# The MLP's first product with tokens on partitions: weights as the moving operand, squares transposed back

## The chip, the cores and the metric

The kernel runs on one core of a Trainium2 chip. The metric is device time in microseconds (us), lower is better. Three timed runs of the kernel before gave 1779.45, 1779.96 and 1781.57 us.

## The reference, cut to what matters

The program computes two blocks over 256 tokens of width 2048: two layers of a mixed attention block, then a Fourier mixing block with an MLP. Only the MLP is touched:

```python
def sqrelu_mlp(h, w1, w2):
    return jnp.square(jax.nn.relu(h @ w1)) @ w2
```

Here `h` is 256 x 2048, `w1` is 2048 x 8192 and `w2` is 8192 x 2048, all in float32.

## The kernel before, in words

**Arithmetic.** Every float32 operand is split into a high part and a rest, both of type fp32r. A product then takes three TensorE matmuls: high by high, rest by high, high by rest. ScalarE makes the high part of a weight slice (`split_hi`, L349, tile `whi`) and VectorE the rest (`split_lo`, L356, tile `wlo`).

**Steps.** The work is cut into steps. One step is half a loaded weight unit: 128 x 1024 weights, that is two k-tiles of 512 columns. The MLP has four quarters `q` of 2048 hidden features. A quarter has 64 steps `s`, in eight groups of eight steps; `n = s // 8`. Groups 0 to 3 compute 512 hidden features each (first product, sum over 2048 inputs). Groups 4 to 7 multiply the quarter's 2048 hidden features into 512 output columns each (second product).

**First product before** (`pair_half`, L395). Weights stand still and activations move: for each k-tile and each 128 columns of weights, one matmul takes `whi` against `H[:, :, k, :]`, 512 columns wide (high and rest of the activations side by side), and one takes `wlo` against `Hhi`, 256 wide. That is 16 matmuls a step, 6144 moving columns. The result has hidden features on partitions and fills four PSUM banks a group; groups use banks 0 to 3 and 4 to 7 in turn.

**After a group** (ScalarE L828 to L833, VectorE L1204 to L1215), at the iterations s = 8, 16, 24, 32: ScalarE copies the half that holds the cross terms (`cross`), VectorE adds it (`pre`), then multiplies max(pre, 0) by pre (`sqr`); ScalarE copies to `Yhi`, VectorE subtracts to `Ylo`. `Yhi` and `Ylo` are the operands of the second product.

**Second product** (`tm_half`, L381, the same before and after). Activations stand still and weights move, tokens come out on partitions: 12 matmuls a step, each 512 columns wide, 6144 moving columns. A group fills two banks, `pair[n - 4]`.

**Order of the engines.** Each engine runs a written list. In iteration s ScalarE first splits the weights of step s + 3 (`AHEAD` = 3); `whi` has four buffers, so this waits until step s - 1 is done:

```python
            if step >= HIR:
                act.wait_ge(half_used, step - HIR + 1)
```

VectorE in iteration s makes the rest of step s + 3, then, where one is due, adds one 128 x 1024 unit of a modulation product to `modacc` (`mod_unit`, L895, its operand `modw` comes by DMA), then does the work after a group. Modulation units are due in the MLP at s = 10 to 20 of quarter 0 and s = 10 to 25 of quarter 1. Their column sums (`mod_sums`) go to TensorE at s = 37 of both quarters, into bank 7.

**Start of the MLP.** Sixteen transposed tiles of `X` fill all eight banks. `x2_pair` turns them into `Hhi` and `Hlo` two at a time, in VectorE, ScalarE, VectorE (`vtmp` L1163, L810, L1168). TensorE may write a bank once its tiles are in `vtmp`: before, group 0 waits for eight of them (`x2_val`), and step s for `x2_lo` of 2s + 2. Three pairs are made ahead of the loop, the others in the iterations s = 0 to 4, each behind the weight split of its iteration.

Of the kernel before, what the change touches and what calls it, by code (L numbers as in the profile page):

```python
# [5 lines left out]
F32 = mybir.dt.float32  # L6
# [7 lines left out]
P = 128  # L14
# [173 lines left out]
def build_program(nc, x, memt, positions, small, w_in, w_uq, w_ukv, w_mk, w_mv, w_o, post_g,  # L188
# [3 lines left out]
    with ctx:  # L192
        origin = nc.sbuf_base + (-nc.sbuf_base) % 64

        def at(name, shape, kb, dt=F32):
            return nc.alloc_sbuf_tensor_at(name, shape, dt, offset=origin + int(kb * 1024))
# [51 lines left out]
        pq = at("pq", [P, 2, 2, SEQ], 48)  # L248
        mix = at("mix", [P, 2, 2, SEQ], 52)
        rowb = [at(f"rowb{i}", [P, D], A + 44 + 8 * i) for i in range(2)]  # L250
        cross = at("cross", [P, CT, SEQ], A + 4)
        pre = at("pre", [P, CT, SEQ], A + 28)
        sqr = at("sqr", [P, CT, SEQ], A + 32)
        vtmp = at("vtmp", [P, 4, SEQ], A + 36)
        fin = at("fin", [P, MT, D], A + 36)
        modw = [at(f"modw{i}", [P, 1024], A + 61 + 4 * i) for i in range(MRING)]
# [31 lines left out]
        def bank(g):  # L288
# [28 lines left out]
            "csx_ready", "ab_ps", "ab_out", "ab_val", "f_ps", "f_pq", "f_mix", "f_hi", "f_lo"))  # L317
        x2_T, x2_rot, x2_row, x2_rowed, x2_val, x2_hi, x2_lo = map(sem, (
            "x2_T", "x2_rot", "x2_row", "x2_rowed", "x2_val", "x2_hi", "x2_lo"))
        m_cross, m_pre, m_sq, m_hi, m_lo = map(sem, ("m_cross", "m_pre", "m_sq", "m_hi", "m_lo"))  # L320
        fin_step, stored = sem("fin_step"), sem("stored")

        def flat(ap):
# [38 lines left out]
        def halves(step, width, nk):  # L362
            n = nk * width
            hi = whi[step % HIR][:, 0:n].rearrange("p (k n) -> p k n", n=width)
            lo = wlo[step // 2 % RAW][:, (step % 2) * n:(step % 2) * n + n].rearrange("p (k n) -> p k n", n=width)
            return hi, lo
# [14 lines left out]
        def tm_half(step, ps, act_in, k0, nk, first, last, width):  # L381

            hi, lo = halves(step, width, nk)
            ah, al = act_in
            for kk in range(nk):
                k = k0 + kk
                for t in range(MT):
                    o = ps[:, t * 512:t * 512 + width]
                    tok = slice(t * P, (t + 1) * P)
                    mm(o, ah[:, k, tok], hi[:, kk, :], first and kk == 0, False)  # L390
                    mm(o, ah[:, k, tok], lo[:, kk, :], False, False)
                    w = mm(o, al[:, k, tok], hi[:, kk, :], False, last and kk == nk - 1)
            return w

        def pair_half(step, b0, k0, nk, first, last):  # L395


            hi, lo = halves(step, 512, nk)
            for kk in range(nk):
                k = k0 + kk  # L400
                for t in range(4):
                    cols = slice(t * P, (t + 1) * P)
                    mm(banks[:, b0 + t, :], hi[:, kk, cols], H[:, :, k, :], first and kk == 0, False)
                    w = mm(banks[:, b0 + t, 0:SEQ], lo[:, kk, cols], Hhi[:, k, :], False, last and kk == nk - 1)
            return w

        def ukv_half(step, ps, k, first, last):
# [172 lines left out]
        def _(act):  # L580
# [239 lines left out]
            for q in range(4):  # L820
                base = ML_H + 64 * q
                for s in range(64):
                    if base + s + AHEAD < END_H:
                        split_hi(act, base + s + AHEAD)
                    if q == 0 and 2 * (s + AHEAD) < KT:
                        x2_round(2 * (s + AHEAD))
                        x2_round(2 * (s + AHEAD) + 1)
                    if s in (8, 16, 24, 32):  # L828
                        j = s // 8 - 1
                        act.wait_ge(half_used, base + s)  # L830
                        nc.scalar.activation(cross[:, :, :], banks[:, 4 * (j % 2):4 * (j % 2) + 4, SEQ:], ACT.Copy).then_inc(m_cross, 1)
                        act.wait_ge(m_sq, 4 * q + j + 1)
                        nc.scalar.activation(Yhi[:, 4 * j:4 * j + 4, :], sqr[:, :, :], ACT.Copy).then_inc(m_hi, 1)  # L833
                    if q == 2 and s == 40:
                        act.wait_ge(r_T, 2)
                        nc.scalar.activation(rows[1][:, :], M[3][0:KT, 0:P], ACT.Copy).then_inc(rows_ready, 1)
                    if q == 3 and s in (41, 49, 57):
                        whole_squares(s // 8 - 5)
# [3 lines left out]
        def _(dve):  # L842
# [346 lines left out]
            for q in range(4):  # L1189
                base = ML_H + 64 * q  # L1190
                for s in range(65):
                    if s < 64 and base + s + AHEAD < END_H:
                        split_lo(dve, base + s + AHEAD)
                    if q == 0 and 2 * (s + AHEAD) < KT:
                        x2_pair(2 * (s + AHEAD))
                    if s < 64:
                        mod_added(base + s)
                        mod_step(base + s)
                    if q == 2 and s == 2:
                        dve.wait_ge(mod_out, 12)  # L1200
                        tt(R[:, KT:], mod(5), ng(3), ALU.mult).then_inc(r_ready, 1)
                    if q == 3 and s in (42, 50, 58):
                        final_gain(s // 8 - 5)
                    if s in (8, 16, 24, 32):  # L1204
                        j = s // 8 - 1
                        n = 4 * q + j + 1
                        dve.wait_ge(m_cross, n)
                        tt(pre[:, :, :], banks[:, 4 * (j % 2):4 * (j % 2) + 4, 0:SEQ], cross[:, :, :], ALU.add).then_inc(m_pre, 1)
                        dve.wait_ge(m_pre, n)

                        nc.vector.scalar_tensor_tensor(flat(sqr[:, :, :]), flat(pre[:, :, :]), 0.0, flat(pre[:, :, :]),  # L1211
                                                       ALU.max, ALU.mult).then_inc(m_sq, 1)
                        dve.wait_ge(m_hi, n)
                        tt(Ylo[:, 4 * j:4 * j + 4, :], sqr[:, :, :], Yhi[:, 4 * j:4 * j + 4, :].bitcast(F32),
                           ALU.subtract).then_inc(m_lo, 1)  # L1215
                    if s in (40, 48, 56, 64):
                        j = s // 8 - 5
                        dve.wait_ge(half_used, base + s)
                        part = otok[:, :, j * 512:(j + 1) * 512]
                        mine = pair[j].rearrange("p (t n) -> p t n", t=MT)  # L1220
                        if q == 0:
                            nc.vector.tensor_copy(part, mine).then_inc(acc_dve, 1)
                        else:
                            dve.wait_ge(acc_dve, DVE1 + 4 * q)
                            tt(part, mine, part, ALU.add).then_inc(acc_dve, 1)
# [11 lines left out]
        def _(pe):  # L1237
# [218 lines left out]
            for q in range(4):  # L1456
                for s in range(64):
                    n = s // 8
                    step = ML_H + 64 * q + s
                    if step in MOD_SUM:  # L1460
                        pe.wait_ge(m_pre, 4 * q + 4)
                        mod_sums(step)
                    if q == 2 and s == 38:
                        pe.wait_ge(m_pre, 4 * q + 4)
                        pe.wait_ge(r_ready, 2)
                        nc.tensor.transpose(M[3][0:KT, 0:P], R[:, KT:], ident[:, :]).then_inc(r_T, 1)
                    if s % 8 == 0:

                        if n < 2:
                            if q:  # L1470
                                pe.wait_ge(acc_dve, DVE1 + 4 * (q - 1) + 2 * n + 2)
                            else:
                                pe.wait_ge(x2_val, 8 * n + 8)
                        elif n < 4:
                            pe.wait_ge(m_pre, 4 * q + n - 1)
                        else:
                            pe.wait_ge(m_pre, 4 * q + (3 if n < 6 else 4))
                    if q < 2 and n == 7 and s % 8 == 0:
                        sums_read(step)
                    if q == 2 and n == 7 and s % 8 == 0:  # L1480
                        pe.wait_ge(rows_ready, 2)
                    if q == 0 and n < 1:
                        pe.wait_ge(x2_lo, 2 * s + 2)
                    if n == 4:
                        pe.wait_ge(m_lo, 4 * q + (s - 32) // 2 + 1)
                    pe.wait_ge(lo_ready, step + 1)
                    k0 = 2 * (s % 8)
                    if n < 4:
                        w = pair_half(step, 4 * (n % 2), k0, 2, k0 == 0, k0 == 14)
                    else:  # L1490
                        w = tm_half(step, pair[n - 4], (Yhi, Ylo), k0, 2, k0 == 0, k0 == 14, 512)
                    w.then_inc(half_used, 1)
# [44 lines left out]
```

## Time and profile before

| what | value |
|---|---|
| median of three runs | 1779.96 us |
| the profiled execution, its own time | 1779.79 us |
| its span (first to last instruction) | 1778.0 us |
| TensorE matmul busy | 1707.7 us, 96% |
| VectorE busy | 1169.4 us, 66% |
| ScalarE busy | 833.7 us, 47% |
| mean granted TensorE clock | 0.987 of 2.4 GHz |
| DMA | 408.29 MB, mean 230 GB/s |

An engine's busy time counts instructions that overlap in its pipeline once. The time of a matmul in the trace contains its way through the array, so the spacing of starts, not the duration of one, is what a matmul costs in a row of them. The granted clock has two levels here, 1.0 (2.4 GHz) and 0.5 (1.2 GHz). In brackets at the end of a row stands how long the engine had been idle before it and what ended that.

### The profile page before, as it was taken

To read this page: it belongs to the slowest core of one execution; us is meant where nothing else is said; L and a number is where in the kernel's file an instruction comes from. 1 tells how busy PE (TensorE), PEld (TensorE's weight loads), DVE (VectorE), ACT (ScalarE), POOL (GpSimd) and SP (SyncE) were. 2 spreads that over 40 slices of the span, in tenths; PEclk is the share of its full clock that TensorE was granted. 3 is DMA by queue.
4 is the path that set the end of the run, shared out by engine and by line. 5 is a ranking of instruction groups with operands and counts; after the bars stand their busy time and mean duration, and the time that the engine had idled before them with its cause. 6 is when DMAs were issued, how large, how long until landed. Compare 5 with 4: busy or idle time off the path is not lost.

```text
span 1778.0 us, 24585 instructions
## 1 busy us (share of the span) xinstructions
PE 1707.7 (96%) x10182; PEld 1526.7 (86%) x10182; DVE 1169.4 (66%) x1243; ACT 833.7 (47%) x1134; POOL 22.4 (1%) x35
## 2 busy tenths in 40 slices
PE   5999999999999999999979969999999999999997
PEld 5899999988889999998878858888888888888885
DVE  6677756687777866677748868644774455445554
ACT  5556545444655645544444444433443344334442
POOL 0010000000100000000000000000000000000000
PEclk9999999999999999999989989999999999999999
DMA  7587656698667857688837828656875555566553
GB/s 267 180 314 282 238 180 242 219 344 311 213 219 272 316 188 248 208 297 283 302 107 264 318 93 316 193 182 194 298 248 190 189 189 189 190 213 190 189 190 118
DMA packets 184927, 408.29 MB, mean 230 GB/s; under 512 B 8912, under 2 KB 21488, under 8 KB 184048
## 3 DMA queue, kind: packets, MB, share of 16 engines
q1 hardware_dynamic: 183808, 406.40, 66.6%
q8 instruction: 81, 1.33, 0.3%
q10 hardware_dynamic: 1008, 0.32, 0.1%
q14 instruction: 30, 0.25, 0.0%
HBM read 404.58 MB, written 2.11 MB: 229 GB/s over the span
## 4 chain that ended last, share of the span: by engine, by line
PE 89%; DVE 4%; DMA 4%; ACT 1%; issue 1%; POOL 0%; SPq 0%; DVEq 0%; ACTq 0%; POOLq 0%
PE banks L360 88%; DMA modw<-in_w_mod 3%; DVE modacc L895 1%; DVE wlo L356 1%; PE banks L1313 1%; DVE X L870 1%; DMA ropev<-in_rope_c 0%; ACT junk L583 0%; PE banks L1276 0%; ACT whi L349 0%; POOL sc L551 0%; DVE otok L844 0%; ACT junk L590 0%; DVE X L1233 0%; DVE sqr L1211 0%
## 5 line engine op out<-in xcount | busy, mean ns | idle before, releaser
L356 DVE TENSOR_TENSOR wlo<-raw,whi 128x1024 fp32r<-128x1024 f32 (+3 forms) x576 | 682.7, 1191 | 484.7 <-ACT whi L349 483.3
L349 ACT ACTIVATE whi<-raw 128x1024 fp32r<-128x1024 f32 (+3 forms) x576 | 590.5, 1031 | 735.7 <-PE banks L360 693.9
L360 PE MATMUL banks<-H,whi 128*128 128x256 f32 (+1 forms) x3072 | 744.4, 326 | 12.7 <-DVE vtmp L1163 7.7
L360 PE MATMUL banks<-H,wlo 128*128 128x256 f32 x2048 | 579.5, 283 | 0.0
L360 PEld LDWEIGHTS banks<-H,whi 128*128 128x128 f32 x3072 | 516.1, 191 | 63.2 <-DVE vtmp L1163 8.0
L360 PE MATMUL banks<-whi,Y 128*128 128x512 f32 x1536 | 475.6, 390 | 0.0
L360 PEld LDWEIGHTS banks<-H,wlo 128*128 128x128 f32 x2048 | 391.5, 191 | 0.1
L360 PEld LDWEIGHTS banks<-whi,Y 128*128 128x128 f32 x1536 | 288.5, 188 | 59.9
L360 PE MATMUL banks<-wlo,Y 128*128 128x512 f32 x768 | 299.3, 390 | 0.0
L895 DVE SCALAR_TENSOR_TENSOR modacc<-modw,cv,modacc 128x1024 f32<-128x1024 f32 x180 | 230.2, 1279 | 25.2 <-DMA modw<-in_w_mod 24.9
L360 PEld LDWEIGHTS banks<-wlo,Y 128*128 128x128 f32 x768 | 144.3, 188 | 29.5
L360 PE MATMUL banks<-whi,H 128*128 128x512 f32 (+1 forms) x512 | 149.8, 374 | 0.0
L360 PEld LDWEIGHTS banks<-whi,H 128*128 128x128 f32 x512 | 94.8, 190 | 15.0
L360 PE MATMUL banks<-wlo,H 128*128 128x512 f32 (+1 forms) x256 | 95.3, 372 | 0.0
L360 PEld LDWEIGHTS banks<-wlo,H 128*128 128x128 f32 x256 | 48.7, 190 | 7.4
L360 PE MATMUL banks<-memh,whi 128*128 128x256 f32 x128 | 38.2, 298 | 16.5 <-DVE wlo L356 16.5
L724 ACT ACTIVATE prob<-banks,sc 128x256 f32<-128x256 f32 x48 | 22.3, 470 | 55.0 <-DVE sc L1030 55.0
L833 ACT ACTIVATE Y<-sqr 128x1024 fp32r<-128x1024 f32 x16 | 17.0, 1062 | 52.5 <-DVE sqr L1211 52.5
L360 PEld LDWEIGHTS banks<-memh,whi 128*128 128x128 f32 x128 | 25.7, 201 | 17.0 <-issue 16.9
L360 PE MATMUL banks<-memh,wlo 128*128 128x256 f32 x128 | 37.3, 292 | 0.0
L360 PE MATMUL banks<-meml,whi 128*128 128x256 f32 x128 | 37.3, 292 | 0.0
L767 ACT ACTIVATE prob<-prob,sc 128x256 f32<-128x256 f32 x48 | 21.8, 502 | 22.2 <-DVE sc L1034 22.0
(183 smaller groups left out, 1223.3 us busy)
## 6 DMA issues: line engine op xcount, KB each, us to landing
modw<-in_w_mod SPq DMA_DIRECT2D x192, 512.0 KB, 6.2
raw<-in_w_in SPq DMA_DIRECT2D x72, 1024.0 KB, 5.2
raw<-in_w_mlp_in SPq DMA_DIRECT2D x64, 1024.0 KB, 5.2
raw<-in_w_mlp_out SPq DMA_DIRECT2D x64, 1024.0 KB, 5.0
raw<-in_w_o SPq DMA_DIRECT2D x32, 1024.0 KB, 5.3
raw<-in_w_fnet SPq DMA_DIRECT2D x16, 1024.0 KB, 5.2
raw<-in_w_mv SPq DMA_DIRECT2D x8, 1024.0 KB, 5.4
raw<-in_w_mk SPq DMA_DIRECT2D x7, 1024.0 KB, 5.4
```

Of the source, the lines that this page charges most:

```text
L349: nc.scalar.activation(whi[step % HIR][:, 0:n], raw[u % RAW][:, (step % 2) * n:(step % 2) * n + n], ACT.Copy).then_inc(hi_ready, 1)
L356: nc.vector.tensor_tensor(wlo[u % RAW][:, part], raw[u % RAW][:, part], whi[step % HIR][:, 0:n].bitcast(F32), ALU.subtract).then_inc(lo_re ...
L360: return nc.tensor.matmul(o, a, b, start=start, stop=stop, skip_group_check=True)
L724: w = nc.scalar.activation(prob[:, b, t, :], M[b][:, t * SEQ:(t + 1) * SEQ], ACT.Exp, scale=scale, bias=sc[:, NM + 2 * b + t:NM + 2 * b + ...
L767: w = nc.scalar.activation(prob[:, b, t, :], prob[:, b, t, :], ACT.Copy, scale=sc[:, RINV + 2 * b + t:RINV + 2 * b + t + 1])
L833: nc.scalar.activation(Yhi[:, 4 * j:4 * j + 4, :], sqr[:, :, :], ACT.Copy).then_inc(m_hi, 1)
L870: nc.vector.scalar_tensor_tensor(X[:, t, :], otok[:, t, :], sc[:, OR + t:OR + t + 1], X[:, t, :], ALU.mult, ALU.add).then_inc(x_new, 1)
L895: nc.vector.scalar_tensor_tensor(modacc[:, :], modw[j % MRING][:, :], co, modacc[:, :], ALU.mult, ALU.add).then_inc(mod_used, 1)
L1313: i = nc.tensor.transpose(M[2][:, kt * SEQ + t * P:kt * SEQ + (t + 1) * P], prob[:, b, t, kt * P:(kt + 1) * P], ident[:, :])
```

## The change: what it does

The first product uses `tm_half` as the second does: `Hhi` and `Hlo` stand still and the weights move, so the result has tokens on partitions, 512 hidden features wide, in two banks (`pair[n % 2]`). The work after a group becomes: ScalarE takes the Relu of both banks into `rel` (iterations 8, 16, 24, 32); VectorE squares it into `sqr`; TensorE, ahead of the matmuls of steps 9, 17, 25 and 33, transposes `sqr` in eight 128 x 128 pieces into `pair[2 + j % 2]`; ScalarE copies those banks to `Yhi` and VectorE subtracts to `Ylo` in iterations 10, 18, 26, 34. The waits for banks follow the new use.

```diff
-        cross = at("cross", [P, CT, SEQ], A + 4)
-        pre = at("pre", [P, CT, SEQ], A + 28)
-        sqr = at("sqr", [P, CT, SEQ], A + 32)
+        rel = at("rel", [P, MT, 512], A + 28)
+        sqr = at("sqr", [P, MT, 512], A + 32)
...
                     if s in (8, 16, 24, 32):
                         j = s // 8 - 1
                         act.wait_ge(half_used, base + s)
-                        nc.scalar.activation(cross[:, :, :], banks[:, 4 * (j % 2):4 * (j % 2) + 4, SEQ:], ACT.Copy).then_inc(m_cross, 1)
-                        act.wait_ge(m_sq, 4 * q + j + 1)
-                        nc.scalar.activation(Yhi[:, 4 * j:4 * j + 4, :], sqr[:, :, :], ACT.Copy).then_inc(m_hi, 1)
+                        if q or j:
+                            act.wait_ge(m_sq, 4 * q + j)
+                        nc.scalar.activation(flat(rel[:, :, :]), pair[j % 2], ACT.Relu).then_inc(m_rel, 1)
+                    if s in (10, 18, 26, 34):
+                        j = s // 8 - 1
+                        act.wait_ge(m_T, 4 * q + j + 1)
+                        nc.scalar.activation(flat(Yhi[:, 4 * j:4 * j + 4, :]), pair[2 + j % 2], ACT.Copy).then_inc(m_hi, 1)
...
                     if s in (8, 16, 24, 32):
                         j = s // 8 - 1
-                        n = 4 * q + j + 1
-                        dve.wait_ge(m_cross, n)
-                        tt(pre[:, :, :], banks[:, 4 * (j % 2):4 * (j % 2) + 4, 0:SEQ], cross[:, :, :], ALU.add).then_inc(m_pre, 1)
-                        dve.wait_ge(m_pre, n)
-
-                        nc.vector.scalar_tensor_tensor(flat(sqr[:, :, :]), flat(pre[:, :, :]), 0.0, flat(pre[:, :, :]),
-                                                       ALU.max, ALU.mult).then_inc(m_sq, 1)
-                        dve.wait_ge(m_hi, n)
-                        tt(Ylo[:, 4 * j:4 * j + 4, :], sqr[:, :, :], Yhi[:, 4 * j:4 * j + 4, :].bitcast(F32),
+                        dve.wait_ge(m_rel, 4 * q + j + 1)
+                        tt(sqr[:, :, :], rel[:, :, :], rel[:, :, :], ALU.mult).then_inc(m_sq, 1)
+                    if s in (10, 18, 26, 34):
+                        j = s // 8 - 1
+                        dve.wait_ge(m_hi, 4 * q + j + 1)
+                        tt(flat(Ylo[:, 4 * j:4 * j + 4, :]), pair[2 + j % 2], flat(Yhi[:, 4 * j:4 * j + 4, :]).bitcast(F32),
                            ALU.subtract).then_inc(m_lo, 1)
...
+                    if s in (9, 17, 25, 33):
+
+                        j = s // 8 - 1
+                        pe.wait_ge(m_sq, 4 * q + j + 1)
+                        if j >= 2:
+                            pe.wait_ge(m_lo, 4 * q + j - 1)
+                        elif q:
+                            pe.wait_ge(acc_dve, DVE1 + 4 * (q - 1) + 3 + j)
+                            if j and q == 3:
+                                pe.wait_ge(rows_ready, 2)
+                        else:
+                            pe.wait_ge(x2_val, KT)
+                        if j and q in (1, 2):
+                            sums_read(step)
+                        for f in range(4):
+                            for t in range(MT):
+                                i = nc.tensor.transpose(pair[2 + j % 2][:, f * SEQ + t * P:f * SEQ + (t + 1) * P],
+                                                        sqr[:, t, f * P:(f + 1) * P], ident[:, :])
+                        i.then_inc(m_T, 1)
                     if step in MOD_SUM:
-                        pe.wait_ge(m_pre, 4 * q + 4)
+                        pe.wait_ge(m_lo, 4 * q + 4)
                         mod_sums(step)
...
                         if n < 2:
                             if q:
-                                pe.wait_ge(acc_dve, DVE1 + 4 * (q - 1) + 2 * n + 2)
+                                pe.wait_ge(acc_dve, DVE1 + 4 * (q - 1) + n + 1)
                             else:
-                                pe.wait_ge(x2_val, 8 * n + 8)
-                        elif n < 4:
-                            pe.wait_ge(m_pre, 4 * q + n - 1)
+                                pe.wait_ge(x2_val, 4 * n + 4)
+                        elif n < 6:
+                            pe.wait_ge(m_rel, 4 * q + n - 1)
                         else:
-                            pe.wait_ge(m_pre, 4 * q + (3 if n < 6 else 4))
+                            pe.wait_ge(m_lo, 4 * q + n - 3)
...
-                        w = pair_half(step, 4 * (n % 2), k0, 2, k0 == 0, k0 == 14)
+                        w = tm_half(step, pair[n % 2], (Hhi, Hlo), k0, 2, k0 == 0, k0 == 14, 512)
```

## Rows read from the trace of the kernel before

**Rows 1.** The page: the chain that ended last, by line.

```profile
PE banks L360 88%; DMA modw<-in_w_mod 3%; DVE modacc L895 1%; DVE wlo L356 1%; PE banks L1313 1%; DVE X L870 1%; DMA ropev<-in_rope_c 0%; ACT junk L583 0%; PE banks L1276 0%; ACT whi L349 0%; POOL sc L551 0%; DVE otok L844 0%; ACT junk L590 0%; DVE X L1233 0%; DVE sqr L1211 0%
```

**Rows 2.** Windows, TensorE alone, from one step's start to another's.

```profile
1072.20:1140.04 67.84, 67.84 (x386) 1.00 0.79 271
1163.70:1228.98 65.28, 65.28 (x289) 1.00 0.61 193
959.05:980.80 21.75, 21.75 (x97) 1.00 0.96 356
```

**Rows 3.** Windows of the 32 transposes of X (L1439) alone; fourth number: granted clock.

```profile
1032.00:1035.40 3.40, 3.36 (x16) 3.39 (x17) 0.50 0.00 0
1035.40:1037.20 1.80, 1.75 (x16) 1.51 (x14) 0.99 0.00 0
```

**Rows 4.** Timeline of quarter 2 from the start of step 8: start, duration, instruction.

```profile
1433.04 0.40 PE L360 MATMUL banks<-H,whi 128*128 128x512 f32 x1
...
1433.30 1.06 ACT L349 ACTIVATE whi<-raw 128x1024 fp32r<-128x1024 f32 x1 [1.77 <-PE banks L360]
...
1434.26 1.01 ACT L831 ACTIVATE cross<-banks 128x1024 f32<-128x1024 f32 x1
...
1434.39 1.23 DVE L356 TENSOR_TENSOR wlo<-raw,whi 128x1024 fp32r<-128x1024 f32 x1 [1.61 <-ACT whi L349]
...
1435.53 1.22 DVE L844 TENSOR_TENSOR pre<-banks,cross 128x1024 f32<-128x1024 f32 x1
```

**Rows 5.** Line 892, VectorE's multiplication of one tile by a column.

```profile
L892 DVE TENSOR_SCALAR modacc<-modw,cv x12: 734/748/754, 82.7 to 1261.1; 128x1024 f32<-128x1024 f32 x12
```

**Rows 6.** Timeline of step 16 of quarter 0, its start and VectorE's modulation unit.

```profile
1094.83 0.40 PE L360 MATMUL banks<-H,whi 128*128 128x512 f32 x1
...
1097.52 1.28 DVE L895 SCALAR_TENSOR_TENSOR modacc<-modw,cv,modacc 128x1024 f32<-128x1024 f32 x1
1098.72 1.22 DVE L844 TENSOR_TENSOR pre<-banks,cross 128x1024 f32<-128x1024 f32 x1
```

**Rows 7.** Timeline of quarter 1, from the start of step 24 to step 28.

```profile
1296.83 0.40 PE L360 MATMUL banks<-H,whi 128*128 128x512 f32 x1
...
1304.29 1.22 DVE L844 TENSOR_TENSOR pre<-banks,cross 128x1024 f32<-128x1024 f32 x1
...
1310.30 0.50 PE L360 MATMUL banks<-H,whi 128*128 128x512 f32 x1 [2.02 <-DVE wlo L356]
```

**Rows 8.** Windows of all engines (PE, PEld, DVE, ACT, POOL), clock, DMA share, GB/s.

```profile
1257.00:1303.00 46.00, 46.00 (x262) 39.96 (x261) 39.82 (x34) 19.86 (x20) 0.00 (x0) 1.00 0.97 340
```

**Rows 9.** Timeline at the start of the MLP, to the start of its step 8.

```profile
1040.74 0.87 DVE L1163 SCALAR_TENSOR_TENSOR vtmp<-banks,A,mrow 128x256 f32<-128x256 f32 x2
...
1046.64 0.91 ACT L810 ACTIVATE H<-vtmp,modT 128x256 fp32r<-128x256 f32 x2 [1.69 <-DVE vtmp L1163]
1047.06 0.80 PE L360 MATMUL banks<-H,whi 128*128 128x512 f32 x1 [7.72 <-DVE vtmp L1163]
...
1052.64 1.06 ACT L349 ACTIVATE whi<-raw 128x1024 fp32r<-128x1024 f32 x1 [5.09 <-PE banks L360]
...
1066.58 0.88 DVE L1168 SCALAR_TENSOR_TENSOR H<-vtmp,modT,H 128x256 fp32r<-128x256 f32 x2 [0.19 <-ACT H L810]
...
1072.21 0.40 PE L360 MATMUL banks<-H,whi 128*128 128x512 f32 x1
```

**Rows 10.** Windows of all engines: stretches in which TensorE idled, and those behind.

```profile
246.50:248.90 2.40, 0.00 (x0) 0.00 (x0) 1.30 (x2) 1.00 (x1) 0.00 (x0) 1.00 0.88 355
250.30:253.70 3.40, 3.40 (x11) 2.83 (x11) 0.57 (x1) 0.20 (x1) 0.00 (x0) 0.51 0.00 0
...
1308.50:1310.20 1.70, 0.00 (x0) 0.00 (x0) 1.70 (x3) 1.70 (x3) 0.00 (x0) 1.00 0.52 83
1310.30:1313.70 3.40, 3.40 (x19) 3.03 (x20) 3.40 (x4) 1.60 (x3) 0.00 (x0) 1.00 0.72 276
...
1042.30:1052.50 10.20, 5.44 (x17) 4.68 (x18) 4.94 (x10) 2.76 (x5) 0.00 (x0) 0.50 0.00 0
```

More of the change, by code:

```diff
@@ L319, in build_program @@
             "x2_T", "x2_rot", "x2_row", "x2_rowed", "x2_val", "x2_hi", "x2_lo"))
-        m_cross, m_pre, m_sq, m_hi, m_lo = map(sem, ("m_cross", "m_pre", "m_sq", "m_hi", "m_lo"))
+        m_sq, m_T, m_hi, m_lo = map(sem, ("m_sq", "m_T", "m_hi", "m_lo"))
+        m_rel = sem("m_rel")
         fin_step, stored = sem("fin_step"), sem("stored")
@@ L392, in tm_half @@
                     w = mm(o, al[:, k, tok], hi[:, kk, :], False, last and kk == nk - 1)
[L393 to L404, printed above, removed]
             return w
@@ L1459, in _ @@
                     step = ML_H + 64 * q + s
+                    if s in (9, 17, 25, 33):
[16 more added lines that the diff above has]
+                        i.then_inc(m_T, 1)
                     if step in MOD_SUM:
-                        pe.wait_ge(m_pre, 4 * q + 4)
+                        pe.wait_ge(m_lo, 4 * q + 4)
                         mod_sums(step)
                     if q == 2 and s == 38:
-                        pe.wait_ge(m_pre, 4 * q + 4)
+                        pe.wait_ge(m_lo, 4 * q + 4)
                         pe.wait_ge(r_ready, 2)
```

## The prediction

> **What bounds the kernel now.** I read the chain that ended last first: matmuls of one line hold 88% of it, no other engine over 4% [rows 1]. So TensorE's own spacing sets the time, and other work counts only where TensorE stops for it. Next I read windows that run from one step's start to another's. Twenty-four steps of the first product take 67.84 us, 2.827 each; twenty-four of the second take 65.28, 2.720 each, though both stream 6144 columns a step [rows 2]. The reader should see that 16 matmuls, half of them 256 wide, cost 0.107 us more than 12 of 512. Third, the timeline around a group's end, where the new wait stands [rows 4], the same place where modulation units run [rows 6, 7], and the start of the MLP [rows 9].
>
> **Part 1, spacing.** `tm_half` with `H` at rest runs in the Fourier block's projection: 21.75 us for eight steps, 2.719 each [rows 2]. So `H` as operand costs nothing extra, and all 128 first-product steps gain 0.107 us: **-13.7**.
>
> **Part 2, transposes.** 16 groups times 8. None of these exists before, the nearest are the transposes of `X`: 16 in 1.75 us at full clock, 0.109 each [rows 3]. 128 x 0.109 = **+14.0**. At half clock they would cost 0.21 each (3.36 us for 16), which bounds them at +26.9; I take the full clock, since that is what these steps have [rows 2].
>
> **Part 3, the wait for the square.** Ahead of step 9 (and 17, 25, 33) TensorE waits for `m_sq`, and the matmuls of that step and everything after stand behind it; ScalarE's later splits and the weight loads wait for their steps in turn. When does the square come? ScalarE's split of step 11 starts 0.26 us into step 8 and, in list order, the Relu can start where `cross` did, 1.22 us in, and end at 2.23 (1.01 us long). VectorE first makes the rest for step 11, and is free where `pre` started, 2.49 us in [rows 4]. The square has two operands in SBUF, as `wlo` has, 1.23 us; the hand-off between engines is 0.03 (`whi` ends at 1434.36, `wlo` starts at 1434.39). So TensorE is released 3.75 us into a step that is 2.72 long: 1.03 us late. Thirteen of the 16 groups have this case: **+13.4**. A multiplication with one tile operand takes 0.75 us [rows 5]; a tile multiplied by itself is not in the trace, so its price lies between 0.75 and 1.23, and I take 1.23, as it is issued with two tile operands like `wlo`. The lower end makes 16 waits 0.48 shorter, 7.7 in all.
>
> In the other three (step 16 of quarter 0, steps 16 and 24 of quarter 1) a modulation unit stands in VectorE's list ahead of the square. At step 16 of quarter 0 VectorE came to `pre` 3.89 us into the step [rows 6]; with square and hand-off 5.15, so 2.43 late. If no load is late the unit costs 1.20 (its start to the start of `pre`, [rows 6]) and the wait is 1.03 + 1.20 = 2.23. At step 24 of quarter 1 VectorE came to it only 7.46 us in [rows 7], which would be 6.0 late; there the weights and `modw` come at 340 GB/s with the DMA engines 97% busy [rows 8]. Two waits earlier in that quarter give the loads over 3 us more, so I take 2.4 for all three: **+7.3**, between 6.7 and 10.9.
>
> **Part 4, start of the MLP.** TensorE idles 7.72 us there, until `x2_val` is 8 [rows 9]. Group 0 now needs banks 0 and 1 alone, four tiles, and these are in `vtmp` at 1041.6. What is late next is the chain of pairs. In iteration 1 ScalarE's split waited 5.09 us, until step 0 was done, and started at 1052.64; now it can start when ScalarE is free, 1046.64 + 0.91 = 1047.55, so 5.1 earlier, and the last pair is done at 1067.46 - 5.1 = 1062.4. Step 7 needs it, so step 8 starts at 1062.4 + 2.7 = 1065.1, not 1072.21: 7.1 earlier, 0.9 of it in part 1 already, so 6.2. The clock was at half level from 1042.3 to 1052.5, until 5.4 us after TensorE's start [rows 10]. If it again holds TensorE for 5.4 us, steps 0 to 7 end at 1041.7 + 5.4 + (21.8 - 2.7) = 1066.2, a gain of 5.1; if for all of 10.2 us, 2.7. I take the middle of the first two: **-5.7**, between -6.2 and -2.7.
>
> **Part 5, a stop that goes.** In quarter 1 TensorE stopped 2.02 us for a late `wlo` [rows 7]; VectorE was behind because `pre`, `sqr` and the rest stood between its splits and its modulation units. `pre` goes, and the waits of part 3 give VectorE time. **-2.0**, or 0 if loads are as late as before.
>
> **Part 6, the clock.** After one idle stretch of 2.4 us the next 3.4 us have a granted clock of 0.51, half level, which loses 1.7 us of work; after another, of 1.7 us, it stays 1.00 [rows 10]. The three long waits are in between, so I take one half for each: 3 x 0.5 x 1.7 = **+2.6**, between 0 and 5.1. The thirteen short waits, 1.03 us, are shorter than both; I take none.
>
> The Trainium skill, page "TensorE: Matmul & The Clock Gate", section "Part 4: PE-mode transpose", says that transposes don't count as activity for full clock. Here the trace disagrees: with nothing but transposes since 1032.0 the clock rose from 0.50 to 0.99 at 1035.4 [rows 3]. By the page, a wait and its eight transposes would be one pause of 1.9 us or more, and that is a rival below.
>
> **At nothing.** The Relu takes `cross`'s place at its length; the copy to `Yhi` is as long from PSUM (1.01 for `cross`) as any 1024-wide one. Both later works run in iterations 10, 18, 26, 34, after the step that holds the transposes, so nothing waits for `m_T` or `m_hi`. VectorE's 16 `pre` are saved, off the path except in part 5. The waits on banks in groups 1 to 7 are met long before. The column sums at step 37 now wait for `Ylo` of the fourth group: its subtract ends near 3.7 us into step 34, over 4 us ahead. Without that cover the sums, twice, would stop TensorE for what is missing.
>
> **Sum.** -13.7 + 14.0 + 13.4 + 7.3 - 5.7 - 2.0 + 2.6 = +15.9, on the profiled execution's 1779.79 (span 1778.0, 1.8 around it), which is 0.2 under the median: **1796 us**. A change of under 0.2% (3.6 us) is about what a measurement here can't tell from none.
>
> **Rivals.**
> - *The idle time of ScalarE and VectorE hides the square* (faster). For it: ScalarE idled 1.77 us ahead of its split [rows 4]. If the square is there when step 9 comes, parts 3 and 6 are nothing: 1779.8 - 13.7 + 14.0 - 5.7 - 2.0 = 1772. It decides from a mean wait of 0.46 us down (7.4 over 16). Against: that idle time lies ahead of the split, which waits for the step before, not between split and square. Chance 0.05.
> - *A tile times itself runs at one-operand speed*: 1796 - 7.7 = 1788. For: only one tile is read. Against: two operands are issued. 0.08.
> - *Late loads in quarter 1*: the wait at step 25 is 6.0 (+3.6), the old stop stays (+2.0), every long wait drops the clock (+2.5): 1804. For: DMA at 97% and steps that want weights faster. Against: the waits themselves. 0.14.
> - *Transposes count as idle*: each of the 16 groups is followed by 3.4 us at half level, 16 x 1.7 = 27.2 in place of 2.6: 1820. Against: [rows 3]. 0.05.
> - *The spacing does not come*, because weights that move meet `H` otherwise than in the Fourier block: 13.7 less gain, 1809. Against: [rows 2]. 0.02.
>
> The forecast has the remaining 0.66. The low end goes to the one-operand rival with a better start, 1787. The high end goes to the late loads with a worse start (up to +3.0), 1806; outside are the first and the two last rivals, 0.12, and little else. Slower in all cases but the first, save a few mishaps near zero: faster 0.05, within 0.2% 0.03, slower 0.92.
>
> **What would show it.** Windows over eight steps of a first product without a group's end: 2.72 a step (part 1). TensorE's waits: 16 for `sqr`, thirteen near 1.0 us and three near 2.4 (part 3); the eight transposes 0.9 us long (part 2). TensorE's first matmul of the MLP near 1041.7, step 8 near 1065 to 1066 (part 4). No wait for `wlo` in quarter 1 (part 5). A granted clock of 0.5 after at most the three long waits (part 6). I am wrong if the waits are under half a microsecond, or if the clock is low after most groups.

## The result

The changed kernel takes 1802.31 us in the median of four runs (1801.62 to 1803.23), the kernel before 1779.7 on the same chips; the ratio is 1.0121, 95% interval 1.0102 to 1.0140. It is slower, as forecast; 1796 was forecast. The profiled execution took 1803.23 us (span 1801.4), 23.4 more than the one of before.

**The chain that ended last**, from the page of the changed kernel, answers to [rows 1]:

```profile
PE banks L360 83%; DMA modw<-in_w_mod 3%; DVE wlo L356 2%; DVE modacc L887 2%; ACT whi L349 1%; PE banks L1465 1%; DVE sqr L836 1%; PE banks L1302 1%; DVE X L862 1%; DMA raw<-in_w_mk 0%; DMA ropev<-in_rope_c 0%; ACT junk L571 0%; PE banks L
```

The matmuls lose five points of the chain. The transposes (L1465), the square and the weight split, none of which the chain named at this size before, stand there now.

**Windows of TensorE** in the changed kernel: eight steps of a first product without a group's end, then a plain group (steps 8 to 15 of quarter 2), then the three groups with a modulation unit (steps 16 to 23 of quarter 0, 16 to 23 and 24 to 31 of quarter 1). The columns are those of [rows 2].

```profile
1233.06:1254.82 21.76, 21.76 (x97) 1.00 0.62 193
...
1446.42:1470.20 23.78, 22.89 (x105) 1.00 0.55 177
1089.73:1118.40 28.67, 24.48 (x105) 0.94 0.72 243
1278.60:1305.96 27.36, 24.50 (x105) 0.94 0.85 304
1305.96:1333.76 27.80, 24.48 (x105) 0.94 0.55 194
```

A step without a group's end now takes 21.76 / 8 = 2.720 us, that of the second product. A plain group (one without a modulation unit ahead of its square) takes 2.0 us more than 21.76, the three others 6.9, 5.6 and 6.0 more, and in those the mean granted clock is under 1.

**The timeline around the start of step 9**, quarter 2, answers to [rows 4]:

```profile
1446.69 1.06 ACT L349 ACTIVATE whi<-raw 128x1024 fp32r<-128x1024 f32 x1 [1.66 <-PE banks L360]
...
1447.66 1.01 ACT L821 ACTIVATE rel<-banks 128x1024 f32<-128x1024 f32 x1
1447.79 1.23 DVE L356 TENSOR_TENSOR wlo<-raw,whi 128x1024 fp32r<-128x1024 f32 x1 [1.49 <-ACT whi L349]
...
1448.93 1.22 DVE L836 TENSOR_TENSOR sqr<-rel 128x1024 f32<-128x1024 f32 x1
1448.93 0.39 PE L360 MATMUL banks<-whi,H 128*128 128x512 f32 x1
...
1450.20 1.09 PE L1465 MATMUL banks<-ident,sqr 128*128 128x128 f32 x8 [0.89 <-DVE sqr L836]
```

Split, Relu, split, square come one after the other, and the last matmul of step 8 starts when the square starts. The next would start 0.227 us later (2.72 / 12), at 1449.15; the transposes start at 1450.20, when the square is done: 1.05 us late. The 0.89 in brackets is smaller by 0.16, because idle time counts from the modelled end of the last matmul, which lasts 0.39.

**Who waited for whom**, TensorE alone, from the MLP's start to its end (total, times, longest):

```profile
PE banks L1465 <- DVE sqr L836: 21.9, 16, 4.2
PE banks L360 <- DVE vtmp L1155: 2.3, 1, 2.3
```

All 16 groups wait for the square. The wait at the start is 2.3 us where it was 7.72 [rows 9], and no wait for `wlo` is left [rows 7].

**One of the long waits**, step 16 of quarter 0, in VectorE's and TensorE's timelines, answers to [rows 6]:

```profile
1094.34 1.28 DVE L887 SCALAR_TENSOR_TENSOR modacc<-modw,cv,modacc 128x1024 f32<-128x1024 f32 x1 [2.02 <-DMA modw<-in_w_mod]
1095.54 1.22 DVE L836 TENSOR_TENSOR sqr<-rel 128x1024 f32<-128x1024 f32 x1
```

```profile
1096.81 1.45 PE L1465 MATMUL banks<-ident,sqr 128*128 128x128 f32 x8 [4.19 <-DVE sqr L836]
```

VectorE waited 2.02 us for a load of `modw`, with the square behind it. With the 0.16 the wait is 4.35 us; the other two are 2.86 + 0.16 = 3.02 and 3.32 + 0.16 = 3.48. The clock behind each, in windows of all engines as in [rows 10]:

```profile
1097.40:1100.80 3.40, 3.40 (x12) 2.83 (x11) 1.69 (x2) 0.00 (x0) 0.00 (x0) 0.50 0.50 192
1285.10:1288.60 3.50, 3.50 (x12) 2.82 (x10) 1.52 (x2) 0.00 (x0) 0.00 (x0) 0.51 0.54 210
1312.40:1315.90 3.50, 3.50 (x14) 3.01 (x13) 2.04 (x2) 0.00 (x0) 0.00 (x0) 0.51 0.02 7
...
1424.00:1780.00 356.00, 348.92 (x1566) 287.37 (x1565) 183.94 (x157) 151.00 (x154) 0.00 (x0) 1.00 0.55 183
```

All three long waits are followed by a stretch at half level; from 1424 us to 1780, with eight plain groups, the granted clock is 1.00, and so it is around the five other plain groups.

### The profile page after: what moved, and what is told of

Its sections match the earlier page's. It is cut to its first block, busy times and chain, and to the rows that moved or that the text cites. A ratio compares the mean times of both kernels' runs of the same rounds, so it can differ in the third digit from the quotient of the medians.

```text
span 1801.4 us, 23832 instructions
## 1 busy us (share of the span) xinstructions
PE 1717.3 (95%) x9798; PEld 1516.7 (84%) x9798; DVE 1151.4 (64%) x1227; ACT 835.6 (46%) x1134; POOL 22.0 (1%) x35
## 3 DMA queue, kind: packets, MB, share of 16 engines
q8 instruction: 78, 1.28, 0.3%
## 4 chain that ended last, share of the span: by engine, by line
PE 85%; DVE 6%; DMA 4%; ACT 2%; issue 1%; POOL 0%; ACTq 0%; DVEq 0%; SPq 0%; POOLq 0%
PE banks L360 83%; DMA modw<-in_w_mod 3%; DVE wlo L356 2%; DVE modacc L887 2%; ACT whi L349 1%; PE banks L1465 1%; DVE sqr L836 1%; PE banks L1302 1%; DVE X L862 1%; DMA raw<-in_w_mk 0%; DMA ropev<-in_rope_c 0%; ACT junk L571 0%; PE banks L1265 0%; POOL sc L539 0%; DVE otok L836 0%
## 5 line engine op out<-in xcount | busy, mean ns | idle before, releaser
L360 PE MATMUL banks<-whi,H 128*128 128x512 f32 (+1 forms) x1536 | 473.0, 387 | 2.3 <-DVE vtmp L1155 2.3
L360 PE MATMUL banks<-H,whi 128*128 128x256 f32 x2048 | 381.6, 288 | 2.8 <-DVE wlo L356 2.8
L360 PEld LDWEIGHTS banks<-whi,H 128*128 128x128 f32 x1536 | 289.9, 190 | 58.3 <-DVE vtmp L1155 2.6
L360 PEld LDWEIGHTS banks<-H,whi 128*128 128x128 f32 x2048 | 323.1, 193 | 5.0 <-issue 1.6
L360 PE MATMUL banks<-wlo,H 128*128 128x512 f32 (+1 forms) x768 | 296.6, 386 | 0.0
L360 PE MATMUL banks<-H,wlo 128*128 128x256 f32 x1024 | 290.7, 284 | 0.0
L360 PEld LDWEIGHTS banks<-H,wlo 128*128 128x128 f32 x1024 | 197.1, 193 | 0.0
L360 PEld LDWEIGHTS banks<-wlo,H 128*128 128x128 f32 x768 | 146.2, 190 | 27.5
L1465 PE MATMUL banks<-ident,sqr 128*128 128x128 f32 x128 | 18.6, 292 | 21.9 <-DVE sqr L836 21.9
L1465 PEld LDWEIGHTS banks<-ident,sqr 128*128 128x128 f32 x128 | 14.4, 145 | 28.6 <-DVE sqr L836 28.6
```

The costliest lines, as they stand in the source:

```text
L360: return nc.tensor.matmul(o, a, b, start=start, stop=stop, skip_group_check=True)
L1465: i = nc.tensor.transpose(pair[2 + j % 2][:, f * SEQ + t * P:f * SEQ + (t + 1) * P], sqr[:, t, f * P:(f + 1) * P], ident[:, :])
```

## The experiments

All runs are of kernels made from the changed one; times are medians, ratios are against the kernel before on the same chip. Its own median was 1779.7 us beside the changed kernel and 1781.12 to 1783.28 in the later rounds. So a run is set beside the changed kernel by what each takes more than the kernel before; for the changed kernel that is 22.6 us. Where a run's times lie far apart, the length of its MLP in the trace, from the first `vtmp` to the last `otok`, is given as well: 728.1 us before, 750.8 in the changed kernel.

**One step later.** The transposes stand at the next step, copy and subtract one iteration later.

```diff
-                    if s in (9, 17, 25, 33):
+                    if s in (10, 18, 26, 34):
...
-                    if s in (10, 18, 26, 34):
+                    if s in (11, 19, 27, 35):
```

> All 16 groups of transposes stand one step later (10, 18, 26, 34), the copy and the subtract behind them one iteration later; nothing else changes. Theory (TensorE stops because the square is not ready when step 9 begins): the thirteen waits of 1.05 us go, the three long ones (4.35, 3.02, 3.47 us in the changed kernel) shrink by one step of 2.72 us to 1.6, 0.3 and 0.75, and the half-level stretches behind them (4.8 us) go, so 13.6 + 8.2 + 4.8 = 26.6 us less: about 1776, faster than the kernel before. Rival (the cost is in handing the tiles through TensorE, wherever it stands): 1799 to 1805. Second rival (the second product now waits for Yhi and Ylo, made a step later): the gain comes back as waits at steps 37 and 38, over 1790.

Measured 1777.21 us, ratio 0.9967 (0.9952 to 0.9982): 3.9 us faster than the kernel before, so 26.5 under the changed one, where 26.6 was expected. The waits of TensorE for the square and the window of a plain group:

```profile
PE banks L1465 <- DVE sqr L836: 3.8, 3, 1.4
```

```profile
1430.78:1453.47 22.69, 22.69 (x105) 1.00 0.58 186
```

Three waits are left, those behind modulation units, and a plain group costs 22.69 - 21.76 = 0.93 us. Both rivals fall: the work between the engines was not dear, only its place.

**The unit behind the square.** VectorE squares first in iterations 8, 16, 24 and 32, then adds the modulation unit.

```diff
-                        mod_step(base + s)
+                        if s not in (8, 16, 24, 32):
+                            mod_step(base + s)
...
                         tt(sqr[:, :, :], rel[:, :, :], rel[:, :, :], ALU.mult).then_inc(m_sq, 1)
+                        mod_step(base + s)
```

> VectorE does the square ahead of the modulation unit in the iterations 8, 16, 24, 32. Theory (the three long waits are late loads of modw, standing in VectorE's list ahead of the square): these three waits become 1.05 us like the others, 7.7 us less, and the half-level stretches go, 4.8 us less: about 1790. Rival (the load is the limit of that stretch, and VectorE stopped behind the square instead of ahead of it makes the weights' rest late): the same microseconds come back as waits for wlo, 1798 to 1803.

Measured 1791.01 us, 1.0051 (1.0033 to 1.0068): 9.9 over the kernel before, so 12.7 less than the changed one, where 12.5 was expected. The trace shows 16 waits, fifteen of 0.89 and one of 1.02, and no half level in the MLP's steps behind the start:

```profile
PE banks L1467 <- DVE sqr L836: 14.3, 16, 1.0
```

**Transposes twice.**

```diff
-                        for f in range(4):
+                        for f in (0, 1, 2, 3, 0, 1, 2, 3):
```

> Each of the 16 groups of eight transposes is issued twice into the same banks. Theory (each transpose costs TensorE 0.109 us in the open): 128 x 0.109 = 14 us more, about 1816. Rival A (transposes lie under the waits, which would be there anyway): under 5 us more, 1802 to 1807. Rival B (transposes count as idle for the clock): 1.05 us of waiting and 1.9 us of transposes make a pause of 2.9 us 16 times, the granted clock falls behind most of the thirteen short waits too, 1.7 us each: 14 + 20 more, about 1836.

Measured 1817.16 us, 1.0201 (1.0185 to 1.0218): 36.0 over the kernel before, so 13.4 more than the changed one, where 14 was expected. A plain group in this kernel:

```profile
1453.13:1477.77 24.64, 23.75 (x113) 1.00 0.53 171
```

Eight more transposes cost 24.64 - 23.78 = 0.86 us, 0.108 each, at a granted clock of 1.00. So they cost what [rows 3] said, in the open, and behind a wait of a microsecond the clock stays up in all thirteen plain groups. Behind the three long waits, here 2.9 to 3.6 us, it falls as before.

**The old start.**

```diff
-                                pe.wait_ge(x2_val, 4 * n + 4)
+                                pe.wait_ge(x2_val, 8 * n + 8)
```

> The first group of the MLP waits for eight value tiles again, as in the kernel before, and the second for sixteen; nothing else changes. Theory (the earlier start is worth what the chain of pairs allows): 6.2 us more than the changed kernel, about 1808.5. Rival (the pairs bound the start anyway, and step 8 comes at the same time): 0 to 1 us more.

Measured 1810.27 us, 1.0161 (1.0139 to 1.0183): 29.2 over the kernel before, so 6.5 more than the changed one, where 6.2 was expected; the four runs lie between 1806.57 and 1813.29. In the trace TensorE's wait at the start is 7.7 us again, and step 8 comes 6.1 us later, counted from the first `vtmp`. The MLP as a whole is only 3.2 longer (754.0), because the long waits of this execution are 1.4 us shorter in all and one of them has no half level behind it. That one, at step 16 of quarter 0, lasted 3.08 + 0.16 = 3.24 us:

```profile
1101.93 1.09 PE L1465 MATMUL banks<-ident,sqr 128*128 128x128 f32 x8 [3.08 <-DVE sqr L836]
```

```profile
1102.50:1105.90 3.40, 3.40 (x19) 2.85 (x18) 1.71 (x2) 0.01 (x1) 0.00 (x0) 1.00 0.63 246
```

**Later and behind.** Both edits of the first two experiments together.

> Transposes one step later and VectorE's square ahead of the modulation unit. Theory: no wait for the square is left and each of the 16 groups costs its transposes alone, 0.9 us as in the plain groups of the version one step later; against that version the three waits of 1.4, 1.4 and 0.9 us go: about 1773, 0.4 to 0.5% under the kernel before. Rival (the loads of modw set that stretch and the stop comes back as a wait for wlo): 1776 to 1779, like the version one step later.

Measured 1775.8 us, 0.9967 (0.9956 to 0.9977). TensorE waits for no square in this kernel; all groups take 22.6 to 22.7 us. From the first `vtmp` to the last `otok` the MLP takes 720.7 us, in the kernel before 728.1, in the changed one 750.8. The time lies between the theory's 1773 and the rival's 1776 to 1779, nearer to the rival by far; that the rival's wait for `wlo` did not come is read from the trace, not from the time.

**Relu first.** Nothing is moved on TensorE; ScalarE's Relu and VectorE's square go ahead of the splits in their iterations (the lines themselves are unchanged).

```diff
                 for s in range(64):
+                    if s in (8, 16, 24, 32):
+                        ...
+                        nc.scalar.activation(flat(rel[:, :, :]), pair[j % 2], ACT.Relu).then_inc(m_rel, 1)
                     if base + s + AHEAD < END_H:
                         split_hi(act, base + s + AHEAD)
...
                 for s in range(65):
+                    if s in (8, 16, 24, 32):
+                        ...
+                        tt(sqr[:, :, :], rel[:, :, :], rel[:, :, :], ALU.mult).then_inc(m_sq, 1)
                     if s < 64 and base + s + AHEAD < END_H:
                         split_lo(dve, base + s + AHEAD)
```

> The transposes stay at steps 9, 17, 25, 33, but in the iterations 8, 16, 24, 32 ScalarE does the Relu ahead of the weight split and VectorE the square ahead of split and modulation unit. Theory (the wait is list order, not a lack of time): Relu from 0.26 to 1.27 us of the step, square done at 2.5, before the step's end at 2.72, so no wait: about 1773, the same as moving the transposes. Rival (the split behind comes too late for its step, three steps on): waits for wlo appear, over 1780.

Measured 1775.35 us, 0.9959 (0.9943 to 0.9974): 6.0 under the kernel before, 2.4 over the expected 1773. The timeline of step 8 in quarter 2, and TensorE's waits for the square in the whole MLP:

```profile
1428.35 1.03 ACT L816 ACTIVATE rel<-banks 128x1024 f32<-128x1024 f32 x1 [1.60 <-PE banks L360]
...
1429.28 1.05 ACT L349 ACTIVATE whi<-raw 128x1024 fp32r<-128x1024 f32 x1
1429.41 1.23 DVE L836 TENSOR_TENSOR sqr<-rel 128x1024 f32<-128x1024 f32 x1 [1.40 <-ACT rel L816]
1430.56 1.22 DVE L356 TENSOR_TENSOR wlo<-raw,whi 128x1024 fp32r<-128x1024 f32 x1
...
1430.88 1.03 PE L1465 MATMUL banks<-ident,sqr 128*128 128x128 f32 x8
```

```profile
PE banks L1465 <- DVE sqr L836: 0.4, 1, 0.4
```

The square is done at 1430.64 and the transposes begin at 1430.88 without a wait; in all 16 groups one wait of 0.4 us is left. The splits, now behind, still come in time: TensorE has no wait for `wlo` in the MLP, so the rival falls. So the 1.05 us were order in two engines' lists, not a lack of time on them.

**Two steps later.** The numbers of the first experiment raised by one more.

> Transposes two steps later (11, 19, 27, 35), the rest behind them; the modulation unit stays ahead of the square. Theory: no wait for the square (the longest needed 4.35 us behind a step's end, two steps give 5.4), but Ylo of the fourth group ends 1.0 us into step 37, where the column sums of quarters 0 and 1 wait for it, 2 us in all: about 1775. Rival (the second product's matmuls at step 38 wait too): over 1778.

Measured 1781.0 us, 0.9990 (0.9975 to 1.0005): no gain over the kernel before, 6 us over the expectation. By the time alone the rival, over 1778, would hold; but the trace has only the two expected waits for `Ylo` at the column sums, 0.9 us each, none at step 38 and none for the square. One stretch of 3.4 us at half level stands behind the column sums of quarter 0. Its MLP takes 724.6 us, 4 more than later and behind. That explains the order of the two, not all of the 5 us between their medians; the ten runs lie between 1774.52 and 1782.82, and the rest stays open.

**Filled waits.** Work is added: 24 transposes of the constant tile `ident` ahead of each of the three long waits; the real transposes overwrite what they write.

```diff
-                        pe.wait_ge(m_sq, 4 * q + j + 1)
                         if j >= 2:
                             pe.wait_ge(m_lo, 4 * q + j - 1)
...
+                        if (q, j) in ((0, 1), (1, 1), (1, 2)):
+                            for f in range(24):
+                                nc.tensor.transpose(pair[2 + j % 2][:, f % 8 * P:(f % 8 + 1) * P], ident[:, :], ident[:, :])
+                        pe.wait_ge(m_sq, 4 * q + j + 1)
                         for f in range(4):
```

> The changed kernel with 24 more transposes of a constant tile ahead of each of the three long waits, into the banks that the real ones overwrite: 2.6 us of TensorE work inside waits of 3.0 to 4.4 us. Theory A (transposes count as work for the clock, as at the start of the MLP): the three stretches at half level go and the waits end when they ended, 4.8 us less: about 1797.5. Theory B (the Trainium skill, page TensorE: Matmul & The Clock Gate, section Part 4: PE-mode transpose, by which they don't count): the stretches stay, 1802 to 1803.

Measured 1801.38 us, 1.0112 (1.0090 to 1.0135): the interval overlaps that of the changed kernel, and 1797.5 was expected, so the time tells nothing. The trace does. Windows around and behind the three fillings, columns as above:

```profile
1097.00:1107.00 10.00, 10.00 (x62) 8.59 (x61) 6.78 (x6) 3.80 (x4) 0.00 (x0) 1.00 0.83 288
1285.00:1295.00 10.00, 9.20 (x55) 7.87 (x54) 6.91 (x6) 3.03 (x4) 0.00 (x0) 1.00 0.80 276
1312.00:1322.00 10.00, 7.94 (x46) 6.72 (x44) 6.32 (x6) 1.97 (x2) 0.00 (x0) 1.00 0.32 115
```

The granted clock stays at 1.00 after all three, in one of them although 2.06 us of waiting were left. The three groups take 25.5, 26.3 and 27.6 us, 4.4 less together than in the changed kernel; the thirteen others take 0.09 more each, and the MLP is 3.4 shorter (747.4). Theory A holds in the trace of this execution. One long stop without filling left the clock at 1.00 too (the old start), so three of three isn't proof by itself; that the clock rose while TensorE did nothing but transposes [rows 3] says the same.

**Units apart.** The MLP's modulation units are due at two steps in three, so four groups have one ahead of the square.

```diff
         for s in range(10, 36):
-            yield ML_H + 64 * q + s
+            if s % 3 != 2:
+                yield ML_H + 64 * q + s
```

> The changed kernel with the modulation units of the MLP spread to two steps in three (s = 10, 12, 13, 15, 16, 18, 19, 21, 22, 24, 25 and on), so that 1.75 MB instead of 2.1 MB a pair of steps have to come; a unit still stands ahead of the square at steps 16 and 24 of both quarters. Theory (two of the three long waits' extra microseconds are loads of modw that fall behind because the DMA engines are full, 324 to 355 GB/s where 385 are asked for): the unit no longer waits for its load, and the waits at those four steps come to the list order alone, 2.2 to 2.4 us instead of 3.0 to 4.4. The sum of the four is 9 us where it was 10.8 for three and 1.05 for the fourth; with zero to four half-level stretches of 1.7 us behind them 1795 to 1802. Rival (the load is issued late, because the buffer of the unit three before comes free late, whatever the DMA load): waits of 3 us and more stay, 1803 or over.

Measured 1803.39 us, 1.0129 (1.0093 to 1.0165): over the theory's 1795 to 1802, a miss, and where the rival put it; the interval holds that of the changed kernel, so the time can't tell the two kernels apart. In the trace the MLP takes 747.3 us, 3.5 less than in the changed kernel, and the four waits are 2.60, 2.08, 2.50 and 2.08 us of idle time, 2.2 to 2.8 with the 0.16, where the three were 3.0 to 4.35. So most of what the long waits had above the list order goes when fewer loads are asked for, though at the two steps 16 VectorE still idles 0.43 and 0.33 us for the unit's load. The stretches behind the four waits, in order of time:

```profile
1095.90:1099.30 3.40, 3.40 (x18) 2.83 (x17) 0.28 (x1) 0.25 (x1) 0.00 (x0) 1.00 0.32 133
1121.30:1124.70 3.40, 3.40 (x10) 2.63 (x9) 1.04 (x1) 0.00 (x0) 0.00 (x0) 0.50 0.00 0
1284.30:1287.70 3.40, 3.40 (x18) 2.83 (x17) 0.27 (x1) 0.27 (x1) 0.00 (x0) 1.00 0.40 157
1309.00:1312.40 3.40, 3.40 (x12) 2.82 (x11) 1.73 (x2) 0.00 (x0) 0.00 (x0) 0.50 0.17 66
```

The shorter two waits, 2.2 us at the steps 24, are followed by half level, the longer two not.

The rival is not out by this: units further apart free their buffers earlier too, and the DMA queue's waits for a `modw` buffer between 1062 and 1100 us fall from 13.7 us to 1.0. The trace of the changed kernel tells more. The load of the unit of step 16, quarter 0:

```profile
L439 SPq DMA_DIRECT2D modw<-in_w_mod x1: 328/328/328, 1085.4 to 1085.4; - x1
DMA to landing us min/median/max: 8.9/8.9/8.9
```

It was issued at 1085.38, as soon as the unit three before it had left the buffer (1084.08 + 1.28), and landed 8.9 us later; the loads of the other two took 7.6 and 8.1, the median of the MLP's 27 is 6.2. After 6.2 us it would have been there at 1091.6, before VectorE was free for it at 1092.32. So the load is late in flight, and the three buffers keep it from being issued earlier: both have a share. More buffers were not tried.

## Why the prediction was right, and where it was short

The direction and its cause, the wait for the square, are shown by the experiments that move it, from either side: on TensorE (one step later) and on the two engines ahead of it (Relu first). The sum by its own terms:

| part | forecast | measured |
|---|---|---|
| 1 spacing | -13.7 | -13.7 (128 x (2.827 - 2.720)) |
| 2 transposes | +14.0 | +15.4 (16 x 0.96) |
| 3 thirteen short waits | +13.4 | +13.7 (13 x 1.05) |
| 3 three long waits | +7.3 | +10.9 (4.35 + 3.02 + 3.48) |
| 4 start | -5.7 | -6.2 |
| 5 stop in quarter 1 | -2.0 | -2.0 |
| 6 clock | +2.6 | +4.8 (3 x 1.6) |
| sum | +15.9 | +22.9 |

The 0.96 and the 1.6 are what is left of the groups' windows when the waits are taken off, so the check on the sum is the MLP as a whole: 750.8 - 728.1 = 22.7. The profiled executions differ by 23.4; 0.8 of it lies ahead of the MLP, where nothing was changed.

- **Part 1** holds to the digit, and its rival (spacing does not come) falls with it.
- **Part 2** is 0.96 a group, the 2.01 of a plain group less 1.05. The forecast has 0.87, and eight more in the same row do cost 0.86 (transposes twice). In a stream without a wait a group costs 0.93 (one step later): about 0.06 comes with the change from matmuls to transposes and back, and 0.03 more where a wait stands ahead. I priced it from a row that has neither.
- **Part 3, short waits,** was right in each link: Relu 0.97 us behind the split, square 2.50 into the step, 1.22 us long. The one-operand rival falls with that 1.22.
- **Part 3, long waits,** is the step that failed in size: "Two waits earlier in that quarter give the loads over 3 us more, so I take 2.4 for all three". They did not come at list order alone; VectorE waited for `modw` in each. In quarter 0 the unit of step 16 came 4.60 us into the step, not 2.7, though [rows 6] had shown it nearly in time: steps of 2.72 us ask for 2.1 MB a pair of steps, 385 GB/s, and the DMA engines, 96% busy from 1074 to 1094, brought 324. I had put the price of late loads on quarter 1 alone. The unit behind the square shows whose place it was; the units apart show that the waits shorten with fewer loads, and the load of 8.9 us above that the lateness arises in flight.
- **Part 4** came at the good end, and not by the step that gave it. Step 8 starts 24.45 us after the second pair of value tiles (1041.50 to 1065.95), before 31.47 (1040.74 to 1072.21, [rows 9]): 7.0, less 0.9 of spacing, 6.2 (rounded from 6.16). I had the chain of pairs as what ends last. But TensorE waited for no pair: the last one was done at 1063.03, 0.2 us ahead of step 7. What set the time was the start at 1042.42, eight steps (21.76) and 3.4 us at half level (1.7), where I had allowed 5.4 or 10.2. That the two limits lie 0.2 us apart is luck.
- **Part 5** holds: the stop did not come back.
- **Part 6**: three of three, not one half. The rival, that transposes count as idle, falls three times: thirteen groups of wait and transposes, 2.0 us, and the doubled ones, 2.9 us, left the clock at 1.00, and with the fillings it stayed there. The Trainium skill, page "TensorE: Matmul & The Clock Gate", section "Part 4: PE-mode transpose", has the rule that the forecast weighed, that full clock does not engage for transposes; for the float32 transposes of this kernel no run here agrees with it.
- **The faster rival** was wrong for the change as made, and its reasoning half right. Both engines do have the time; the lists did not let them use it. Its price, 1772, is 7.4 under the kernel before; later and behind and Relu first are 5.5 and 6.0 under it. None of that comes from the cheaper product: its 13.7 us are more than spent on the transposes (14.9 at 0.93 a group). What is left is the start (6.2) and the stop that went (2.0).
- **Late loads in quarter 1**, 1804, comes near the measured time, and that is luck: of its three terms only the clock came. The longest wait was 4.35 us, in quarter 0, not 6.0 at step 25, and the old stop did not stay. The range's upper end, this rival with the worse start, adds up to 1807 by its own terms, not 1806, which changes nothing.

## What to carry to other kernels

When a step hands its result through two engines and back to the busy one, write down when each link ends, in list order, against the length of one step; the gain of the cheaper form (13.7 us here) was a tenth of a microsecond a step; a microsecond of transposes a group took it back, and a microsecond of waiting a group made the loss. Add up first whether the hand-over alone, without any wait, leaves something of the gain. Then either let the busy engine come for the result a step later, or put the links of the chain at the head of the other engines' lists, ahead of work that has steps to spare. Look there above all for work with a load of its own: in a stretch where the DMA engines are full, everything behind it in the list inherits the load's lateness (2.02 us of it in quarter 0).

## What the runs showed of the hardware, unexpected

- In the changed kernel a stop of 3.0 to 4.35 us was followed by 3.4 us at half level three times of three; with the transposes twice, 2.9 to 3.6 us, three times of three; with the old start, 2.9 to 3.3 us, twice of three, and not behind one of 3.24; with the units apart, twice of two behind 2.2 us and in neither of two behind 2.7 and 2.8. So in these traces the length of a stop alone does not tell whether the clock falls.
- While TensorE did nothing but transposes, the clock rose from 0.50 to 0.99 [rows 3]; with 24 of them put into a stop it stayed at 1.00 three times of three (filled waits).
- A tile multiplied by itself takes 1.22 us, as two different tiles do, not 0.75 as with one tile operand [rows 5].
